# Long convolutions: the butterflies of the second pass's filter spectra on GpSimd instead of VectorE

### What is the reference?

```python
def fftconv(u, k, bias):
    L = u.shape[1]
    U = jnp.fft.rfft(u, n=2 * L, axis=1)
    K = jnp.fft.rfft(k, axis=0)
    y = jnp.fft.irfft(U * K[None], n=2 * L, axis=1)[:, :L]
    return y + u * bias.astype(jnp.float32)
...
filt = hyena_filters(S, filt_w1[l], filt_b1[l], filt_w2[l], filt_b2[l], filt_w3[l], filt_freq[l])
z = v.astype(f32)
for n, gate in enumerate((x1, x2)):
    k = bidir_kernel(filt[:, n, 0], filt[:, n, 1])
    z = gate.astype(f32) * fftconv(z, k, filt_bias[l, n])
```

### What does the change do?

GpSimd gets a function `turn_filters`, called for pass 1 (`MADE[0]`) ahead of its loop of stores and gate loads. For each half it waits until ScalarE has copied the half's four groups, and does the sums and differences in place. Where VectorE took two operations for a pair (a sum, and "twice one, less the other" in one instruction), GpSimd takes three: difference, doubling, difference. After the last operation of a half it raises `k_turned`, for which VectorE now waits in place of doing `filter_butterflies`. Pass 3 stays with VectorE.

```diff
@@ hyena_phase
+    turn_step = m.sem("turn_step")
+    k_turned = m.sem("k_turned")
...
@@ gpsimd
+        turning = Chain(pool, turn_step)
+
+        def sum_and_difference(x, y):
+
+            turning.then(pool.tensor_tensor(y, x, y, ALU.subtract))
+            turning.then(pool.tensor_scalar(x, x, 2.0, None, ALU.mult))
+            turning.then(pool.tensor_tensor(x, x, y, ALU.subtract))
+
+        def turn_filters(n):
+
+            for fh in range(HF):
+                pool.wait_ge(fwd_copied, k_made(n, fh))
+                k = K[fh][:, :, :, :]
+                sum_and_difference(k[:, 0], k[:, 1])
+                sum_and_difference(k[:, 0], k[:, 2])
+                sum_and_difference(k[:, 1, RE], k[:, 3, RE])
+                turning.then(pool.tensor_tensor(k[:, 1, IM], k[:, 1, IM], k[:, 3, IM], ALU.add))
+                turning.then(pool.tensor_scalar(k[:, 3, IM], k[:, 3, IM], 2.0, None, ALU.mult))
+                pool.tensor_tensor(k[:, 3, IM], k[:, 3, IM], k[:, 1, IM], ALU.subtract).then_inc(k_turned, 1)
+
         for e in range(2):
             load_gate(e)
+        turn_filters(MADE[0])
         for e in range(BARE * RADIX):
...
@@ vector, in butterflies
-            if n in MADE:
+            if n == MADE[0]:
+                dve.wait_ge(k_turned, fh + 1)
+            elif n in MADE:
                 dve.wait_ge(fwd_copied, k_made(n, fh))
                 filter_butterflies(c, k)
```

### Where does the old version spend its time?

How to read it: one execution, slowest core, us unless ns; L and a number is a source line. 1 busy time by engine, 2 the same in 40 slices (tenths; PEclk the granted TensorE clock), 3 DMA queues, 4 the chain that set the end, 5 groups by cost and what they waited for, 6 DMA issues and landing times. The chain is left out here.

```text
span 4045.5 us, 42258 instructions
## 1 busy us (share of the span) xinstructions
PE 3777.4 (93%) x16780; PEld 2855.5 (71%) x16780; DVE 2843.3 (70%) x2593; ACT 1843.4 (46%) x1709; POOL 307.0 (8%) x284
## 2 busy tenths in 40 slices
PE   8989988899999799999999888899499999999998
PEld 3557775788877577777787433577388888888886
DVE  2654444888887665555244798954698888888887
ACT  3233431777776234442011111110277777777776
POOL 0000000101110200000000000000000101011110
PEclk9999999899999899999999999999799999999999
DMA  3012025899997732223244333143599999999998
GB/s 116 6 34 96 17 91 186 321 398 399 398 400 303 252 113 66 76 66 108 79 136 148 119 114 104 52 156 115 196 365 377 375 378 372 381 368 382 374 378 320
DMA packets 422719, 883.15 MB, mean 218 GB/s; under 512 B 21995, under 2 KB 118610, under 8 KB 421429
## 3 DMA queue, kind: packets, MB, share of 16 engines
q1 hardware_dynamic: 381524, 754.45, 51.6%
q0 software_dynamic: 26896, 97.17, 6.9%
q10 hardware_dynamic: 14160, 29.63, 1.9%
HBM read 784.98 MB, written 96.21 MB: 218 GB/s over the span
## 5 line engine op out<-in xcount | busy, mean ns | idle before, releaser
L2324 DVE TENSOR_TENSOR moe_w_rest<-moe_w_w,moe_upper 128x2048 fp32r<-128x2048 f32 x384 | 862.6, 2289 | 161.0 <-ACT moe_upper L2227 84.1
L2227 ACT ACTIVATE moe_upper<-moe_w_w 128x2048 fp32r<-128x2048 f32 x192 | 357.3, 1909 | 239.4 <-PE moe_y_ps L2191 115.9
L2324 DVE TENSOR_TENSOR moe_w_rest<-moe_w_w,moe_upper_w 128x2048 fp32r<-128x2048 f32 x192 | 431.1, 2287 | 14.6 <-ACT moe_upper_w L2245 14.3
L2245 ACT ACTIVATE moe_upper_w<-moe_w_w 128x2048 fp32r<-128x2048 f32 x192 | 357.5, 1910 | 134.9 <-PE moe_up_ps L2165 79.4
L2235 ACT ACTIVATE moe_upper<-moe_w_w 128x2048 fp32r<-128x2048 f32 x192 | 357.2, 1917 | 0.0
L2165 PE MATMUL moe_up_ps<-moe_upper,moe_x_upper 128*128 128x512 f32 x768 | 311.3, 405 | 0.0
L2165 PE MATMUL moe_gate_ps<-moe_upper,moe_x_upper 128*128 128x512 f32 x768 | 305.7, 398 | 4.7 <-DVE moe_x_rest L2337 4.7
L2165 PE MATMUL moe_gate_ps<-moe_w_rest,moe_x_upper 128*128 128x512 f32 x768 | 305.2, 397 | 0.0
L2191 PE MATMUL moe_y_ps<-moe_upper_w,moe_hidT_upper 128*128 128x512 f32 x760 | 302.1, 398 | 3.3 <-DVE moe_hidT_rest L2342 2.8
L2165 PE MATMUL moe_gate_ps<-moe_upper,moe_x_rest 128*128 128x512 f32 x768 | 304.7, 397 | 0.0
L2165 PE MATMUL moe_up_ps<-moe_upper,moe_x_rest 128*128 128x512 f32 x768 | 303.8, 396 | 0.0
(11 more groups left out here) (603 smaller groups left out, 7655.6 us busy)
## 6 DMA issues: line engine op xcount, KB each, us to landing
moe_w_w<-in_expert_w_dram SPq DMA_DIRECT2D x96, 2048.0 KB, 16.5
moe_w_w<-in_w_gate_dram SPq DMA_DIRECT2D x64, 2048.0 KB, 10.5
moe_w_w<-in_w_up_dram SPq DMA_DIRECT2D x64, 2048.0 KB, 9.5
moe_w_w<-in_w_down_dram SPq DMA_DIRECT2D x64, 2048.0 KB, 9.3
tmp_y_rows<-moe_y ACTq DMA_DIRECT2D x32, 512.0 KB, 7.3
block_w_first<-in_w_in_dram SPq DMA_DIRECT2D x20, 512.0 KB, 3.8
tmp_h<-out_xn POOLq DMA_DIRECT2D x16, 512.0 KB, 3.2
tmp_spectra<-held_K ACTq DMA_DIRECT2D x8, 1024.0 KB, 5.1
```

Of the source, the lines that this page charges most:

```text
L2227: act.activation(half(upper1(c), h), half(weights.w1[c % 2], h), ACT.Copy).then_inc(m.w1_rounded, 1)
L2245: act.activation(half(upper2(i, c), h), half(weights.w2[c % 2], h), ACT.Copy).then_inc(m.w2_rounded, 1)
L2324: dve.tensor_tensor(half(rest, h), half(whole, h), half(upper, h).bitcast(F32), ALU.subtract).then_inc(done, 1)
```

### How fast was the old version?

| What | us |
|---|---|
| median of 3 runs | 4043.54 |
| span of the profiled execution, first to last instruction | 4045.5 |
| PE busy | 3777.4 (93%) |
| DVE busy | 2843.3 (70%) |
| ACT busy | 1843.4 (46%) |
| POOL busy | 307.0 (8%) |

### Did it help?

New time over old: 1.0057, so slower.

The changed kernel takes 4066.14 us in the median (4063.2 to 4066.95), the kernel before 4043.53. The ratio is 1.0057 with a 95% interval of 1.0046 to 1.0069: 19 to 28 us slower. The forecast was 4065.8.

What follows compares the result with a forecast made beforehand. VectorE, nearly full (busy 87.45 of 93.5 us), was taken to bound the stretch before pass 1's inverse. Gate 30.4 us late, less 0.54 and 7.55, gives +22.3 on 4043.5: 4065.8 us, range 4047 to 4081.

Steps and rivals of the forecast that it cites:

- the gain behind it: After bank 4, VectorE gets back a 0.54 us wait and the second half's 7.55 us of butterflies.
- The price of the operations: GpSimd's twelve operations a half, priced from clearing and affine select: 17.8 us, or 20.3 us alone with pauses.
- one engine at a time: VectorE's two-SBUF-input butterflies and GpSimd's turns block each other mutually; first turn ends at 2366.3, second at 2397.0.
- The rival of dearer operations: GpSimd's turns take 22.8 us instead of 17.8 a half: +32.4 us, 4076; with starving 4080; chance 13%.
- 15.1 us would be the gain if GpSimd were free: Pass 1's filter butterflies removed from VectorE, six instructions a half, 2 x 7.55 us.
- Starving GpSimd: Rival: VectorE is never held and only GpSimd waits during the turns: +26.7 us, 4070.2; chance 12%.
- No contention: Rival: GpSimd's turns and VectorE do not hinder each other: +3.6 us, 4047.1; chance 12%.
- named as next in line: Pass 1's second input spectra on TensorE would be late next, but hold by 2 us, so no more is added.
- at 4: Sign of being wrong: GpSimd's rows on hytab_K at 4 us, where about 2.1 and 1.1 us were expected.
- VectorE's tail: VectorE's end of pass 0's butterflies before 2348.5, to be stretched from 10.4 to about 26 us.
- the wait at bank 4: VectorE waits about 11 us at bank 4 for the gate's DMA.

Runs made afterwards that it cites:

- no_doublings: Changed kernel with the four multiplications by two of each half left out on GpSimd; 4047.87 us, ratio 1.0015 to the kernel before.
- writes_only: Changed kernel with each GpSimd turn replaced by twelve clearings of parts of K that read nothing; 4052.76 us, ratio 1.0026 to the kernel before.
- signal_only: Changed kernel without the 24 GpSimd operations, its waits and signals kept; 4038.66 us, ratio 0.9989 to the kernel before.
- pass3_half1: Changed kernel with pass 1's filters back on VectorE and GpSimd turning only pass 3's second half; 4049.85 us, ratio 1.0017 to the kernel before.
- gates_first: Changed kernel with the second turn behind the stores of chunks 0 and 1 and loads of gates 2 and 3; 4054.45 us, ratio 1.0028.

### Why was the prediction right, and where two errors met?

**Direction, size and cause** were those of the forecast: GpSimd's turns and VectorE hold each other up, and the gate of bank 4 waits behind both turns. From the possible start of the first turn to its end the forecast had 28.9 us, measured were 28.0; for the second 30.7 and 30.0; from there to bank 4 7.7 and 8.3; the gain behind it -8.1 and -7.6. The sum was +22.3, the trace shows +21.8, and the medians lie 22.6 us apart.

**Two of its terms were wrong by some 5 us a half each, in opposite directions.** The price of the operations was the first. From clearing and the affine select of the earlier trace rows the forecast had 17.8 us of work a turn. Alone it is 4 x 2.34 + 4 x 1.26 + 2 x 2.78 + 2 x 1.49 = 22.9 us: two inputs were close (2.14 and 1.12 forecast), the multiplication was 1.54 and 0.82 in the forecast and is 2.78 and 1.49. The affine select, taken as the nearest row, was the wrong one for it. The second was "one engine at a time". That holds for two inputs (2.03 of 2.34 us), not for the multiplication (0.7 to 0.9 of 2.8). In the first turn the engines share 28.0 us for 22.9 + 10.35 = 33.3 us of work. With the right price and the old rule the forecast would have been about 5 us later in each half, near +32; with the right price and no blocking at all the gate lands near 2337.5 + 2 x 23.9 + 7.7 = 2393.0, 18.7 us late, which makes 18.7 - 8.1 = +10.6. The measured +21.8 lies between. That the sum came within half a microsecond of the trace is luck: the mechanism was right, and its two wrong sizes cancelled. The rival of dearer operations was thus half true, and the time does not show it.

**The rule of the Trainium skill** ("SBUF — State Buffer", section Who interferes with whom) is that an operation of VectorE with two SBUF inputs and one of GpSimd that reads SBUF take the shared port for a whole instruction each, and the other blocks. no_doublings (2.03 of 2.34 us) and writes_only (10.43 us, undisturbed) agree with it; for the multiplication the measurement decides, and it shows 0.7 to 0.9 of 2.8 us.

**A sentence that was wrong:** that 15.1 us would be the gain if GpSimd were free. signal_only gives 7.5. The first half's butterflies were covered by TensorE, whose inverse of pass 0 begins at 2356.83 without idle time before it and so could not begin sooner; the 2.18 us wait of the earlier trace rows was the sign, and only its 2.18 us were counted as slack, in a rival. The sum was not touched, since GpSimd was late there.

**The rivals.** Starving GpSimd: no. VectorE's operations are stretched from 1.22 to 3.25 us, so it is held as well. No contention: no, by the tail of 21.35 us, and by pass3_half1. What was named as next in line came true: pass 1's second input spectra are now copied 0.37 us after VectorE asks for them (the row at 2428.08). Most signs that were named came as they were named. These did not: the multiplications of 3.6 us and more (one took 4.69; "at 4" was named as a sign of being wrong, and for this operation the price was wrong), VectorE's tail, 21.35 us where about 26 were written, and the wait at bank 4, 15.2 us where about 11 were written: VectorE got to bank 4 sooner than the alternation of every operation would have it.

Of the 21.8 us, 11.7 go when the gates are loaded ahead of the second turn (gates_first). 7.8 would be lost to GpSimd's slowness and its queue alone, without any blocking (writes_only, with turns 1.6 us shorter). The parts overlap, so they do not add up.

### What carries over to other kernels?

An elementwise operation moved from a busy VectorE to an idle GpSimd is not free for VectorE. Here each two-input fp32 operation of GpSimd held VectorE's own two-input operations for 2.03 us (1024 elements), while VectorE does the same in 1.22. In pass3_half1, where VectorE has no pause of its own, it was held 14.0 us to be spared 8.7, so there the move loses. Before moving work off an engine, look whether its next wait simply grows by what is saved (half of this work was covered by TensorE), and look what stands behind the new place in the queue: the load of a gate that nobody had waited for, put behind the second turn, cost 11.7 us.

### What did the runs show of the hardware?

- A multiplication of a tensor by a constant on GpSimd takes longer than the difference of two tensors: 2.76 to 2.79 us against 2.34 for 128 x 1024 fp32, 1.49 against 1.26 for 512. It holds VectorE for only 0.7 to 0.9 us of that. This was not expected.
- GpSimd's clearing of memory does not disturb VectorE's two-input operations at all: ten of them took 10.43 us beside it and 10.43 undisturbed.
- VectorE's products with one input in PSUM were not held either, as the sum had it: the evictions beside the turns kept their 0.69 us.
